# Token norms from the transposed tiles, K/V tiles in three passes, and the folds loaded behind the tiles

**Trace summary.** The page is one execution under the profiler, slowest core; times in us unless marked ns, Lnnn a source line. Parts: engine busy times, 40 slices in busy tenths (PEclk is TensorE's granted clock), DMA queues, the critical chain, the costliest instruction groups (busy, mean ns, idle before and its releaser), DMA issues.

```text
span 321.6 us, 3538 instructions; the slowest of 8 cores (313.9 to 321.6 us)
## 1 busy us (share of the span) xinstructions
PE 281.4 (88%) x1341; PEld 185.6 (58%) x1341; DVE 195.9 (61%) x244; ACT 124.5 (39%) x197; POOL 130.6 (41%) x75
## 2 busy tenths in 40 slices
PE   0579989989956997885999999999999999999990
PEld 0227858878744852874877788444443445546770
DVE  1011000458959999999586746576768567576664
ACT  2002003692598914246122204615453533833111
POOL 0000000149164952597300203966763864867000
PEclk9999999999997899799699999999999999999998
DMA  7999999999989510323695200904007643000003
GB/s 189 314 342 336 333 353 343 302 334 337 337 308 300 182 65 0 125 73 130 192 305 223 66 2 8 364 22 126 4 0 255 205 130 130 2 0 0 0 10 123
DMA packets 12164, 55.25 MB, mean 172 GB/s; under 512 B 1099, under 2 KB 1523, under 8 KB 10868
## 3 DMA queue, kind: packets, MB, share of 16 engines
q1 hardware_dynamic: 11060, 50.83, 47.6%
q0 software_dynamic: 1088, 4.19, 4.0%
HBM read 53.97 MB, written 1.05 MB: 171 GB/s over the span
## 4 chain that ended last, share of the span: by engine, by line
PE 53%; DMA 13%; DVE 12%; issue 9%; POOL 4%; ACT 4%; SPq 2%; DVEq 0%; POOLq 0%
PE bank_pair L1446 10%; DMA xf<-in_x_fold 8%; PE bank_pair L1300 7%; PE bank_pair L1433 7%; DMA xt<-in_x_t 6%; PE bank_pair L1434 5%; PE bank_pair L1822 5%; PE bank_pair L81 3%; PE bank_pair L82 3%; PE bank_pair L83 3%; PE bank_pair L1387 3%; ACT square L602 3%; PE bank_pair L1339 2%; POOL keys L475 1%; DVE gate_acc L1782 1%
## 5 line engine op out<-in xcount | busy, mean ns | idle before, releaser
L1829 DVE TENSOR_REDUCE chunk_max<-bank_pair 128x2 f32<-128x1024 f32 (+1 forms) x40 | 44.7, 1117 | 29.6 <-PE bank_pair L1822 29.5
L1300 PE MATMUL bank_pair<-w_kvs,xt 128*128 128x256 f32 x256 | 57.1, 381 | 1.6 <-DMA xt<-in_x_t 1.5
L313 POOL TENSOR_TENSOR prob_sum<-prob_sum,prob 128x1024 f32<-128x1024 f32 x20 | 49.5, 2475 | 14.4 <-DVE prob_sum L313 11.6
L1300 PEld LDWEIGHTS bank_pair<-w_kvs,xt 128*128 128x128 f32 x256 | 48.1, 190 | 10.8 <-DMA xt<-in_x_t 3.9
L720 ACT ACTIVATE prob<-bank_pair 128x1024 f32<-128x1024 f32 x36 | 36.5, 1025 | 43.4 <-PE bank_pair L1434 43.4
L466 POOL TENSOR_TENSOR rstd<-stat_eps,minus_half 128x4 f32<-128x4 f32 x5 | 6.8, 1359 | 77.3 <-ACT stat_eps L606 77.3
L1446 PE MATMUL bank_pair<-prob,v 128*64 128x512 f32 x144 | 37.3, 613 | 0.0
L504 POOL TENSOR_TENSOR w_lo<-w_raw,w_hi 128x1024 fp32r<-128x1024 f32 x8 | 20.7, 2593 | 34.6 <-ACT w_hi L664 34.6
L1433 PE MATMUL bank_pair<-q_hilo,keys 128*128 128x512 f32 x72 | 32.4, 450 | 0.0
L1434 PE MATMUL bank_pair<-q_negm,keys 65*128 65x512 f32 x72 | 28.5, 396 | 0.0
L602 ACT ACTIVATE square<-xf 128x1024 bf16<-128x1024 f32 x20 | 20.9, 1045 | 15.3 <-DMA xf<-in_x_fold 15.3
(11 more groups left out here) (157 smaller groups left out, 517.9 us busy)
## 6 DMA issues: line engine op xcount, KB each, us to landing
xf<-in_x_fold SPq DMA_DIRECT2D x5, 2048.0 KB, 20.4
xt<-in_x_t SPq DMA_DIRECT2D x18, 512.0 KB, 17.2
w_mod<-in_w_mod SPq DMA_DIRECT2D x8, 1024.0 KB, 13.9
w_raw<-in_w_gates SPq DMA_DIRECT2D x8, 512.0 KB, 4.1
w_gate<-in_w_mod SPq DMA_DIRECT2D x8, 512.0 KB, 5.6
w_o<-in_w_o SPq DMA_DIRECT2D x2, 2048.0 KB, 11.3
w_o_hi<-in_w_o POOLq DMA_DIRECT2D x4, 1024.0 KB, 5.2
w_q<-in_w_query SPq DMA_DIRECT2D x1, 2048.0 KB, 16.9
```

The costliest lines, as they stand in the source:

```text
L313: return tensor.tensor_tensor(k.prob_sum[:], before, k.prob[(b * PAIRS + n) % PROBS][:], ALU.add)
L1300: last = nc.tensor.matmul(kv_tile(g)[:, e, :], k.xt[i % XT_SLOTS][:, c, :], weights[:, c, :], start=(c == 0), stop=(c == KD - 1))
L1829: nc.vector.reduce_max(k.chunk_max[:, e:QB // P:OT, kc], max_banks(k, MAX_CHUNKS[kc]), X_AXIS).then_inc(s.max_free, 1)
```

**Old kernel.**

| what | measured |
|---|---|
| time, median of 3 runs (lowest, highest) | 336.01 us (335.92, 336.98) |
| profiled execution, span on its slowest core | 321.6 us; the eight cores 313.9 to 321.6 us |
| TensorE busy | 281.4 us, 88% |
| VectorE, ScalarE, GpSimd busy | 195.9, 124.5, 130.6 us |
| moved by DMA | 55.25 MB |
| DMA rate in the slices of 8 us from 8 to 104 us | 314, 342, 336, 333, 353, 343, 302, 334, 337, 337, 308, 300 GB/s |
| last K/V tile done | 111.9 us into the span |
| first DFT product | 162.0 us |

**Reference program.**

```python
h  = rmsnorm(x, norm_g) * (1 + scale) + shift          # scale, shift, gate = silu(c) @ w_mod + b_mod
hc = rmsnorm(ctx, norm_g) * (1 + scale_c) + shift_c    # the same from c_ctx
p  = h @ w_in                                          # (2048, 1024) @ (1024, 2304)
q  = rope(rmsnorm(p[q], q_g))                          # 8 heads of 64
k  = rope(rmsnorm(p[k], k_g)); v = p[v]                # 2 heads of 64, after them 256 context keys from hc
attn = softmax(q k^T / 8) v
z  = real(fft2(p[f]), ortho) @ w_f                     # over positions and the 128 channels of each of 4 groups
y  = concat(attn * silu(p[ga]), z * silu(p[gf])) @ w_o
out = rmsnorm(x + gate * y, final_g)
```

**Change tried.**

- Tiles: the order is units 0, 1, 2, context, 3. Each transposed tile is squared by ScalarE, VectorE adds up the eight chunks, and a product with a column of ones sums over partitions; from that comes the rstd of the tokens. The core's own rows (1 MB) are loaded by themselves.
- Ten of 18 K/V tiles are split into hi (ScalarE) and lo (GpSimd) parts and take three passes instead of one plain float32 product. The weights are split once.
- The x rows for the folds (eight loads of 1 MB, three buffers) are issued once all tiles are done; the sine part of the fold sums is scaled by ScalarE and added by GpSimd, while VectorE keeps the pairing and the cosine part.
- VectorE evacuates keys to a ring and the values straight to their place; GpSimd's copy goes. The key squares move to ScalarE.
- The products for the maxima use all 128 rows of the query tile instead of two halves of 64 rows.
- The lists of all engines and of the DMA queue are reordered; gate weights come behind the folds' loads, and buffers and PSUM banks are reassigned.

Lines removed from functions stand in the listing above and are left out here; of the new lists the DMA queue's and the first part of TensorE's are shown.

```diff
-KV_BANKS = 6
-ROW_ORDER = (0, 1, FT, 2, 3)
-ROW_SLOTS = 3
-KEY_ORDER = (0, 1, 2, FT, 3)
+UNIT_ORDER = (0, 1, 2, FT, 3)
+UNITS = len(UNIT_ORDER)
+TILES = tuple(4 * t + e for t in UNIT_ORDER for e in range(2 if t == FT else 4))
+RAW_SLOTS = 6
+HIGH_SLOTS = 4
+KV_SLOTS = 10
+KEY_RING = 8
+WHOLE_TILES = (0, 1, 3, 5, 8, 11, SEQ // P, SEQ // P + 1)
+FOLD_SLOTS = (0, 1, 2, 0, 1, 2, 0, 2)
 PARTS = 4
-CTX_UNIT = KEY_ORDER.index(FT)
-UNITS = len(KEY_ORDER)
 MOD_GATE_SLOTS = 4
 MOD_HALF = D // 4
...
+        def load_xt(at):
+            if at >= RAW_SLOTS:
+                sp.wait_ge(s.kv, at - RAW_SLOTS + 1)
+                sp.wait_ge(s.x_sq, at - RAW_SLOTS + 1)
+            sp.dma_start(k.x_raw[at % RAW_SLOTS][:], d["x_t"][TILES[at]]).then_inc(s.xt[at % RAW_SLOTS], 16)
+
+        def load_rows():
+            sp.wait_ge(s.m, 2)
+            sp.dma_start(k.x_rows[:], d["x_own"]).then_inc(s.x_rows, 16)
+
+        def load_pair(a):
+            before = [b for b in range(a) if FOLD_SLOTS[b] == FOLD_SLOTS[a]]
+            if before:
+                sp.wait_ge(s.acc, max(before[-1], 1))
+                sp.wait_ge(s.acc_sine, max(before[-1], 1))
+            else:
+                sp.wait_ge(s.kv, KT)
+                sp.wait_ge(s.x_sum, KT)
+            sp.dma_start(pair_in(a)[:], d["x_fold"][a]).then_inc(s.xf[FOLD_SLOTS[a]], 16)
...
         load_mod(7)
-        load_xt(6)
-        load_rows(0)
         load_xt(7)
+        load_xt(9)
         load_xt(8)
-        load_rows(1)
-        load_xt(9)
         load_xt(10)
         load_xt(11)
         load_rope()
+        load_rows()
+        load_xt(13)
         load_xt(12)
-        load_xt(13)
-        load_rows(2)
         load_xt(14)
-        load_rows(3)
         load_xt(15)
         load_xt(16)
-        load_rows(4)
         load_xt(17)
         load_query_weights()
+        load_pair(0)
+        load_pair(1)
+        load_pair(2)
         load_gate(0)
-        load_coef()
         load_gate(1)
         load_gate(2)
+        load_pair(3)
+        load_pair(4)
+        load_pair(5)
         load_gate(3)
         load_gate(4)
         load_gate(5)
+        load_pair(6)
+        load_pair(7)
+        load_coef()
+        load_gate(6)
+        load_gate(7)
+        load_fourier(1)
+        load_gate_bias()
+        load_mod_gate(2)
+        load_fourier(0)
         load_mod_gate(0)
-        load_gate(6)
-        load_gate_bias()
         load_mod_gate(1)
...
+            v = UNIT_ORDER.index(t)
+            pool.wait_ge(s.eps, v + 1)
+            nc.gpsimd.tensor_tensor(k.rstd[:, t, 0:unit_tiles(t)], k.stat_eps[:, t, 0:unit_tiles(t)],
+                                    k.minus_half[:, 0:unit_tiles(t)], ALU.pow).then_inc(s.rstd, 1)
+
+        def signed_rstd(t):
+            pool.wait_ge(s.rstd, UNIT_ORDER.index(t) + 1)
+            nc.gpsimd.tensor_tensor(k.rstd_sign[:, t, :], k.rstd[:, t, 2:4],
+                                    k.sign[:, 0:1].broadcast_to([P, 2]), ALU.mult).then_inc(s.rsign, 1)
+
+        def own_rstd():
+            pool.wait_ge(s.own_eps, 1)
+            nc.gpsimd.tensor_tensor(k.own_rstd[:], k.own_eps[:], k.minus_half[:, 0:OT], ALU.pow).then_inc(s.own_rstd, 1)
+
+        def tile_low(at):
+            h, slot = split_at(at), at % RAW_SLOTS
+            pool.wait_ge(s.x_hi, h + 1)
+            pool.wait_ge(s.x_sq, at + 1)
+            nc.gpsimd.tensor_tensor(k.x_lo[slot][:], k.x_raw[slot][:], k.x_hi[h % HIGH_SLOTS][:].bitcast(F32),
+                                    ALU.subtract).then_inc(s.x_lo, 1)
+
+        def add_sine(a):
+
+            pool.wait_ge(s.fold_s, a - 1)
+            pool.wait_ge(s.acc_sine, a - 1)
+            nc.gpsimd.tensor_tensor(k.folded[:, 1, :], k.folded[:, 1, :], pair_in(a)[:, 1, :], ALU.add).then_inc(s.acc_sine, 1)
...
+        def tile_square(at):
+            act.wait_ge(s.xt[at % RAW_SLOTS], 16 * (at // RAW_SLOTS + 1))
+            if at >= 2:
+                act.wait_ge(s.x_sum, at - 1)
+            nc.scalar.activation(k.x_sq[at % 2][:], k.x_raw[at % RAW_SLOTS][:], ACT.Square).then_inc(s.x_sq, 1)
+
+        def tile_high(at):
+            h = split_at(at)
+            act.wait_ge(s.xt[at % RAW_SLOTS], 16 * (at // RAW_SLOTS + 1))
+            if h >= HIGH_SLOTS:
+                act.wait_ge(s.kv, SPLIT[h - HIGH_SLOTS] + 1)
+            nc.scalar.activation(k.x_hi[h % HIGH_SLOTS][:], k.x_raw[at % RAW_SLOTS][:], ACT.Copy).then_inc(s.x_hi, 1)
+
+        def token_means(t):
+            act.wait_ge(s.stat, unit_end(t))
+            nc.scalar.activation(k.stat_eps[:, t, 0:unit_tiles(t)], stat_ps[:, 4 * t:4 * t + unit_tiles(t)], ACT.Identity,
+                                 scale=1.0 / D, bias=k.eps_col).then_inc(s.eps, 1)
...
+            act.wait_ge(s.x_rows, 16)
+            for e in range(OT):
+                if e:
+                    act.wait_ge(s.own_sq, e)
+                nc.scalar.activation(k.square[:], k.x_rows[:, e, :], ACT.Square,
+                                     accum_out=k.own_stat[:, e:e + 1]).then_inc(s.own_sq, 1)
+            act.wait_ge(s.own_sq, OT)
+            nc.scalar.activation(k.own_eps[:], k.own_stat[:], ACT.Identity, scale=1.0 / D, bias=k.eps_col).then_inc(s.own_eps, 1)
+
+        def fold_scale(a):
+            t, j = divmod(a, 2)
+            act.wait_ge(s.xf[FOLD_SLOTS[a]], 16 * (pairs_before(a) + 1))
             act.wait_ge(s.rsign, t + 1)
...
+            x = pair_in(a)[:, 1, :]
+            nc.scalar.activation(x, x, ACT.Copy, scale=k.rstd_sign[:, t, j:j + 1]).then_inc(s.fold_c, 1)
+
+        def fold_sine(a):
+
+            act.wait_ge(s.fold_p, a + 1)
+            if a == 1:
+                act.wait_ge(s.stat, KT)
+            out = pair_in(a)[:, 1, :] if a > 1 else k.folded[:, 1, :]
+            nc.scalar.activation(out, pair_in(a)[:, 0, :], ACT.Copy,
+                                 scale=k.fold[:, FOLDS + a:FOLDS + a + 1]).then_inc(s.acc_sine if a == 1 else s.fold_s, 1)
 
         def key_high(t):
...
...
+        def fold_add(a):
+
+            dve.wait_ge(s.fold_p, a + 1)
+            if a == 1:
+                dve.wait_ge(s.stat, KT)
+            before = pair_in(0)[:, 0, :] if a == 1 else k.folded[:, 0, :]
+            if a > 1:
+                dve.wait_ge(s.acc, a - 1)
+            nc.vector.scalar_tensor_tensor(k.folded[:, 0, :], pair_in(a)[:, 0, :], k.fold[:, a:a + 1], before, ALU.mult,
+                                           ALU.add).then_inc(s.acc, 1)
+
+        def tile_sum(at):
+
+            dve.wait_ge(s.x_sq, at + 1)
+            if at >= 4:
+                dve.wait_ge(s.stat, at - 3)
+            nc.vector.reduce_sum(k.x_sum[:, at % 4, :], k.x_sq[at % 2].rearrange("p c t -> p t c"), X_AXIS).then_inc(s.x_sum, 1)
+
+        def key_weights_low(half):
+
+            dve.wait_ge(s.w_kv_hi, half + 1)
+            cs = slice(half * KD // 2, (half + 1) * KD // 2)
+            nc.vector.tensor_tensor(k.w_kv_lo[:, cs, :], k.w_kvs[:, cs, :], k.w_kv_hi[:, cs, :].bitcast(F32),
+                                    ALU.subtract).then_inc(s.w_kv_lo, 1)
+
+        def evacuate(t, half):
+            v = UNIT_ORDER.index(t)
             dve.wait_ge(s.bias_c, 1)
...
+            dve.wait_ge(s.rstd, v + 1)
+            for e in (2 * half, 2 * half + 1):
+                at, i = unit_at(t) + e, 4 * t + e
+                dve.wait_ge(s.kv, at // 2 * 2 + 2)
+                ring = v % 2 * 4 + e
+                nc.vector.scalar_tensor_tensor(k.kv[:, ring:KEY_RING + i + 1:KEY_RING + i - ring, :],
+                                               kv_tile(at).rearrange("p (g n) -> p g n", g=2), tile_rstd(i),
+                                               k.bias_bc[:, 0 if t == FT else 1, :].rearrange("p (g n) -> p g n", g=2),
+                                               ALU.mult, ALU.add).then_inc(s.evac, 1)
...
+        def keys_values(at):
+
+            slot, i = at % RAW_SLOTS, TILES[at]
+            whole = i in WHOLE_TILES
+            weights = k.w_kv if i >= SEQ // P else k.w_kvs
+            if i == SEQ // P:
                 pe.wait_ge(s.w_ctx, 1)
...
+            if at >= KV_SLOTS:
+                pe.wait_ge(s.evac, (at - KV_SLOTS) // 2 * 2 + 2)
+            if whole:
+                pe.wait_ge(s.xt[slot], 16 * (at // RAW_SLOTS + 1))
+            else:
+                pe.wait_ge(s.x_lo, split_at(at) + 1)
+                pe.wait_ge(s.w_kv_lo, 2)
+            for c in range(KD):
+                if at == 0:
+                    pe.wait_ge((s.w_kvs_act, s.w_kvs_dve)[c % 2], c // 2 + 1)
+                if whole:
+                    last = nc.tensor.matmul(kv_tile(at), k.x_raw[slot][:, c, :], weights[:, c, :], start=(c == 0),
+                                            stop=(c == KD - 1))
+                else:
+                    last = split_matmul(nc.tensor, kv_tile(at), k.x_hi[split_at(at) % HIGH_SLOTS][:, c, :],
+                                        k.x_lo[slot][:, c, :], k.w_kv_hi[:, c, :], k.w_kv_lo[:, c, :], c == 0, c == KD - 1)
+            last.then_inc(s.kv, 1)
```

(152 more changed lines are left out.)

817 lines of the change are left out of this document (401 added, 416 removed).

**Effect.** Run time went up by 6.5%.

The changed kernel took 358.7 us (median of 4 runs, 356.4 to 370.15) against 336.4 us before (median of 4 runs); the ratio is 1.065, with a 95% interval from 1.059 to 1.072. It is slower by 6.5%, where 325 us had been forecast.

What follows compares the result with a forecast made beforehand. It took DMA and TensorE to bound the kernel to about 112 us, then VectorE before the DFT, with TensorE full behind; 336 - 5 (K/V stage) - 4 (maxima) - 2 (queues) gave 325 us, range 314 to 337 us.

Steps and rivals of the forecast that it cites:

- The K/V stage done 7 us earlier, then about 50 us of VectorE's work: Before the DFT: VectorE stays full behind the tiles, folds taking 20 us of it; about 5 of 7 us survive.
- The strongest way to a slower result: Before the DFT: late-filled fold buffers and VectorE's queue delay it some 8 us, giving 344 us; slower overall had chance 0.12.
- what the token sums cost TensorE: K/V stage: the token sums give back some 3 us of the gain from three passes.
- Three passes save 7 us: K/V stage: ten tiles in three passes, 2.9 us instead of 3.6 us each, save 7 us in all.
- The last tile is no longer late: K/V stage: 8 MB of rows no longer go before the tiles, so the last tile arrives in time.
- Full rows save 4 us on the maxima: Maximum and score products behind the DFT: 0.72 us instead of 0.76 us, up to 0.1 us each, 4 us for forty.
- The 2 us for a better order of the queues: Reordered queues: 2 us off the total.

Runs made afterwards that it cites:

- short memsets: Changed kernel with GpSimd's lo parts of tiles and gate weights as constants from one memset, sine additions on 128 columns: 335.7 us against 336.3 us before, ratio 0.997.

**Why the prediction was wrong.**

**The main cause.** The kernel became slower, 358.7 us instead of 336.4 us, because VectorE stood still beside GpSimd. The change gave GpSimd long operations that read two tensors from SBUF (the lo parts of ten tiles and six additions of the sine folds; the lo parts of gate weights were there before), and they now run while VectorE, the engine that bounds the kernel up to the DFT, has two-tensor work of its own. Such a VectorE operation stands still until GpSimd's has ended: half rotations of 0.42 us took 2.46 and 2.56 us beside GpSimd operations of 2.5 us, and before the DFT these stretches add up to 29.9 us, 9.1 us in the kernel before. With GpSimd's two-tensor reads replaced by memsets that kept it just as long busy (83.7 us against 86.0 us), and the sine sums cut to 128 columns, the kernel took 337.1 us, where the changed one took 356.0 us on the same chip and the one before 327.4 us; VectorE was 24 us less busy and the DFT came 28 us earlier, at 154.0 us instead of 182.0 us. With short memsets it took 335.7 us beside 336.3 us before. This agrees with the Trainium skill, page "SBUF — State Buffer", section "Who interferes with whom": a VectorE instruction with two SBUF inputs contends with a GpSimd instruction that reads SBUF, and not with one that only writes it. What the sine additions contribute by themselves wasn't measured; without the lo parts of tiles alone 24.4 us of the stretches are left.

**The K/V stage done 7 us earlier, then about 50 us of VectorE's work, so the DFT at 157 us instead of 162 us.** The prediction priced VectorE's work with unhindered durations, each fold operation at 1.3 us, and let nothing that GpSimd does bear on it. That is the step that failed. The six fold additions of one form took 1.86 us on average instead of 1.32 us, and on core 5 VectorE was busy 64 us of the 69.7 us between the last tile and the DFT at 185 us; 20.5 us of these were standing still, and the other 43.5 us even lie below the 50 us forecast. With the long memsets, where VectorE hardly stands still before the DFT, the forecast of this part comes out: on a core at 0.96 of the clock the last K/V tile was done at 103.7 us and the DFT started at 154.0 us, and on the four cores at 0.945 to 0.96 it started at 154.0 to 158.6 us. The strongest way to a slower result that was named, fold buffers that are filled late and VectorE's queue, was to put off the DFT by 8 us and to give 344 us. It named the stage rightly, but neither the cause nor the size: the DFT came 23 us later. The size of the transfers behind the tiles wasn't it: with six folds narrowed to 128 columns on VectorE and every load left whole, the way from the last tile to the DFT took 60.8 us instead of 70.1 us (medians of the eight cores; 50.0 us in the kernel before, 53.4 us with the long memsets).

**The tile sums on VectorE had no term.** The sum counts what the token sums cost TensorE, some 3 us, and puts the sums over eight chunks that VectorE makes for each of 18 tiles at nothing. They take 2.0 us each, 35.3 us in all, and between 60 and 100 us VectorE was busy 38.9 us of 40 (30.4 us before). With each sum over one chunk of eight the last K/V product started at 101.1 us instead of 114.6 us and the DFT 14 us earlier (medians of the cores), and the total was some 9 to 12 us lower. This is a second cause, beside the standing still: VectorE had too much to do in front of the last tile as well. What the sums would cost without the stretches wasn't measured; with the short memsets the kernel makes all of them and is no slower than the one before.

**Three passes save 7 us, the K/V stage ends 7 us earlier.** The stage ended at 115 us instead of 112 us on core 5. TensorE waited there 7.2 us for rotated keys of VectorE. After the longest of these waits, 4.5 us, it ran at half its clock for 6.3 us, and a pass started every 0.21 us; at 0.81 of the clock it was every 0.13 us, where 0.12 us had been forecast from a stretch at full clock. Its mean granted clock from 23 to 115 us was 0.87, in the kernel before 0.96. With the long memsets the stage ended 9 us earlier than in the changed kernel on the same core of the same chip, about where the forecast had it. With all tiles as plain products, and GpSimd's lo parts of tiles gone with them, the last K/V product started at 107.3 us instead of 114.6 us (medians of the cores), and the DFT came 7 to 8 us earlier on the two cores compared. The sum counted TensorE's gain and left out what the lo parts cost on GpSimd and through it on VectorE.

**The last tile is no longer late.** Its load was issued at 83.0 us instead of 89.8 us, and a tile's load took 8.1 us to land instead of 17.2 us. But TensorE had waited for tiles only 1.5 us in the kernel before, and waited 2.2 us in the changed one. There was next to nothing to win here, which the row of the K/V products before showed already.

**Full rows save 4 us on the maxima.** They don't. The stretch from the first maximum product to the second start behind the pair is 0.80 us instead of 0.76 us; a kernel with row halves needed 38.6 us from DFT to first score against 37.1 us, and as long as the changed one from there to the end, so up to 1.5 us are gained. The chain behind the first score took 127.2 us instead of 123.4 us on core 5. TensorE waited there 6.3 us for maxima, 0.2 us before; VectorE, which takes them, stood still beside GpSimd's sums of probabilities, with two lo parts of output weights in a row at 5.91 us and later 6.70 us, 1.22 us each unhindered. The kernel before has these operations too, and no run isolated why they cost more here. The 2 us for a better order of the queues weren't measured by themselves either.

**What was left out altogether: the clock.** Core 5 was granted 0.81 of full speed, between its two levels of 1.2 and 2.4 GHz, from 105 to 145 us and from 185 to 245 us, and 0.65 on average from 145 to 185 us, where TensorE idled 12 us of 40. From DFT to first score, where TensorE is full, that made 42.4 us of 37.1 us (core 2, at 1.00). Between these cores lie 8.7 us of span. The kernel with long memsets shows it too: in one execution the cores of one die took 317 to 322 us at 0.95 to 0.96 and those of the other 330 to 335 us at 0.87 to 0.88. This is most likely what is left between its 337.1 us and the 327.4 us before, since its fast cores equal those of the kernel before on that chip (315 to 326 us). What in the change brings it on wasn't isolated; without three-pass K/V tiles all cores stayed at 0.93 to 0.95 in two of five runs only. The Trainium skill, page "TensorE: Matmul & The Clock Gate", section "Seeing it yourself", tells of a peak-current limiter that takes a whole die to 13/16 of the clock. The level agrees with the 0.81 on core 5; that a whole die goes there doesn't: from 185 to 245 us of this execution cores 4 and 5 were granted 0.81, and cores 6 and 7 of the same die 0.97 and 0.96.

**What to carry to other kernels.**

Before work is moved to GpSimd, look at what VectorE does at that time: an operation that reads two tensors on one may cost the other its whole length, and the profile's page shows it only as a longer mean of unchanged forms. Take the shortest duration of each form, add up the excess, and see which engine it falls on; moving 16 us of additions off the bounding engine is no gain if it stands still for as long. And when an engine bounds a stage, a new source of statistics on it (here 35 us of sums, which ScalarE had made on the side with its squares) has to be priced from a measured operation of that shape. A saving on transfers is worth no more than what the next engine was seen to wait for them, here 1.5 us.

**What the runs showed that I had not expected.**

- Two-tensor operations of VectorE took up to 3.4 us, most of them over 2.4 us, instead of 0.4 to 1.3 us beside GpSimd's two-tensor operations, and kept their 0.42 us beside memsets. Reductions (1.21 us) and operations with one operand in PSUM (0.67 us) kept their length throughout.
- The tile sum, a reduction of 128x1024 to 128x128 with a stride between the added elements, takes 2.0 us; the reduction to 128x2 over neighbours in PSUM takes 1.2 us.
- The mean granted clock of a core with the changed kernel was mostly 0.85 to 0.93, in one run of four on either chip 0.79 to 0.82 on four cores; with the kernel before it was 0.97 to 0.98 in the profiled execution, and on the chip of the long memsets 0.96 to 0.98 on all cores in four of seven runs. The medians of the two dies can differ by 13 us in one execution (319.8 and 332.8 us with the long memsets).
